# Modulation rows summed by VectorE during the conv projections instead of by TensorE in the scan

## What was changed

VectorE now makes the rows in the conv stage. For each of the four rows it takes four parts of `w_mod`, each two of the eight slices of the contracted dimension by all 1024 columns (1 MB), and adds them up with the weights `silu(c)`, one per partition; this leaves one partial sum per partition. The parts have two buffers, which lie over the low-rank inputs and the unshifted keys, values and receptances of the stage before. SyncE issues their loads between those of the projection weights. At the head of the scan TensorE multiplies the partial sums with a matrix of ones, eight products of 512 columns, and ScalarE moves them back. Nothing of the rows is left in the scan's blocks.

```diff
+    LO_AT = cut.at
     lo_w = cut(TT)
     lo_a = cut(TT)
     lo_g = cut(T)
     lora = cut(2, 2, P)
     gw = cut(P)
+    assert cut.at >= LO_AT + 2 * D
+    RAW_AT = cut.at
     kraw = cut(TT + 4)
     vraw = cut(TT + 4)
     rraw = cut(T + 2)
+    assert cut.at >= RAW_AT + 2 * D
...
+    row_weights = [arena[:, at:at + 2 * D].rearrange("p (k n) -> p k n", k=2) for at in (LO_AT, RAW_AT)]
...
-    wmr = cut(KT, 256)
-    silb = cut(KT, P)
+    cut = Cut(MOD + 2048, ARENA - 2048)
+    ones = cut(P)
+    cut = Cut(MOD + 3072, ARENA - 2048)
...
+    ROW_BANKS = [C1[0], C2[0], C1[1], C2[1]]
...
-        def row_load(p, j):
-            if p or j:
-                sp.wait_ge(modulation_rows, 4 * p + j)
-            at = p * D + 2 * D + 256 * j
-            sp.dma_start(wmr, wmod_v[:, :, at:at + 256]).then_inc(wmod_row_weights, 16)
-
         def front(p, b):
             front_loads(p, b)
             read_loads(p, b)
-            row_load(0, 0)
...
-                row_load(p, b)
...
-                row_load(p, 3)
...
-        nc.gpsimd.tensor_copy(silb, silu_col[:, :, 0:1].broadcast_to([P, KT, P])).then_inc(silu_spread, 1)
...
-        def mod_row(p, j):
-
-            act.wait_ge(modulation_rows, 4 * p + j + 1)
-            nc.scalar.activation(rows[:, p, 256 * j:256 * j + 256], C1[j % 2][:, P:P + 256], ACT.Identity).then_inc(modulation_rows_moved, 1)
+        def mod_rows():
+
+            for i in range(8):
+                act.wait_ge(modulation_rows, i + 1)
+                nc.scalar.activation(rows[:, i // 2, 512 * (i % 2):512 * (i % 2) + 512], ROW_BANKS[i % 4][:, :],
+                                     ACT.Identity).then_inc(modulation_rows_moved, 1)
 
...
+            if cp == 0 and cb == 0 and i == 0:
+                pe.wait_ge(modulation_rows_moved, 8)
...
-        def mod_row(p, j):
-
-            if p == 0 and j == 0:
-                pe.wait_ge(silu_spread, 1)
-            if p or j >= 2:
-                pe.wait_ge(modulation_rows_moved, 4 * p + j - 1)
-
-            d = j % 2
-            read = 4 * (3 * p + min(j, 2) - 1) + [1, 1, 1, 3][j]
-            copied = [8 * p - 3, 8 * p, 8 * p + 1, 8 * p + 3][j]
-            if read > 0:
-                pe.wait_ge(state_read_split[d], read)
-            if copied > 0:
-                pe.wait_ge(y_from_state[d], copied)
-            pe.wait_ge(wmod_row_weights, 64 * p + 16 * j + 16)
-            for k in range(KT):
-                m = nc.tensor.matmul(C1[j % 2][:, P:P + 256], silb[:, k, :], wmr[:, k, :], start=k == 0, stop=k == KT - 1)
-            m.then_inc(modulation_rows, 1)
+        def mod_rows():
+            pe.wait_ge(row_steps, 8 * PAIRS + 1)
+            pe.wait_ge(ones_made, 1)
+            for i in range(8):
+                if i >= 4:
+                    pe.wait_ge(modulation_rows_moved, i - 3)
+                nc.tensor.matmul(ROW_BANKS[i % 4][:, :], ones, rows[:, i // 2, 512 * (i % 2):512 * (i % 2) + 512],
+                                 start=True, stop=True).then_inc(modulation_rows, 1)
 
...
-            mod_row(p, b)
...
-                pe.wait_ge(modulation_rows_moved, 4 * p + b + 1)
...
+        def row_load(r, m):
+            sp.dma_start(row_weights[m % 2], wmod_v[:, 2 * m:2 * m + 2, bass.ds(r * D + 2 * D, D)]).then_inc(row_weights_loaded[m % 2], 16)
+
+        sp.wait_ge(aux_products, 7 * PAIRS)
+        row_load(0, 0)
+        sp.wait_ge(shifted, 3 * PAIRS)
+        row_load(0, 1)
         with sp.Fori(1, PAIRS) as q:
             for j, base in enumerate((4, 8, 0)):
                 sp.wait_ge(projections_made, 3 * (q + PAIRS) + j + 1)
                 apart(sp)
                 sp.dma_start(wring[:, j], win_v[:, :, bass.ds(base * P + q * P, P)]).then_inc(win_loaded[j], 16)
+                sp.wait_ge(row_steps, 8 * q - 8 + 2 * j + 3)
+                apart(sp)
+                row_load(q - 1 if j < 2 else q, [2, 3, 0][j])
+            sp.wait_ge(row_steps, 8 * q + 1)
+            apart(sp)
+            row_load(q, 1)
+        for m in range(2, 4):
+            sp.wait_ge(row_steps, 8 * (PAIRS - 1) + 2 * m - 1)
+            row_load(PAIRS - 1, m)
...
+        nc.gpsimd.memset(ones, 1.0).then_inc(ones_made, 1)
...
+        credit(dve, row_steps, 1)
+
+        def row_part(q, m):
+            dve.wait_ge(row_weights_loaded[m % 2], 32 * q + 16 * (m // 2) + 16)
+            for a in range(2):
+                weights, silu = row_weights[m % 2][:, a], silu_col[:, 2 * m + a, 0:1]
+                if m == 0 and a == 0:
+                    nc.vector.tensor_scalar(rows[:, q, :], weights, silu, None, ALU.mult).then_inc(row_steps, 1)
+                else:
+                    dve.wait_ge(row_steps, 8 * q + 2 * m + a + 1)
+                    nc.vector.scalar_tensor_tensor(rows[:, q, :], weights, silu, rows[:, q, :], ALU.mult, ALU.add).then_inc(row_steps, 1)
+
         with dve.Fori(0, PAIRS // 2) as qq:
             for e in range(2):
                 q = 2 * qq + e
                 banks = CONV_BANKS[e]
+                row_part(q, 0)
                 nc.vector.tensor_copy(pp[:, 0:NPAR], par[:, q, :]).then_inc(pair_params, 1)
                 dve.wait_ge(pair_params, q + 6 * PAIRS + 1)
                 dve.wait_ge(projections_evacuated, q + 3 * PAIRS + 4)
                 dve.wait_ge(projections_made, 3 * q + 3 * PAIRS + 5)
                 nc.vector.tensor_tensor(t2[:, 0:T], conv_in[e], psum[banks[1]][:, 0:T], ALU.mult).then_inc(conv_steps, 1)
+                row_part(q, 1)
                 dve.wait_ge(conv_steps, 4 * q + 9)
                 nc.vector.tensor_scalar(cs[:, 0:T], t2[:, 0:T], pp[:, CV1:CV1 + 1], None, ALU.mult).then_inc(conv_steps, 1)
                 dve.wait_ge(conv_steps, 4 * q + 10)
                 z, o = rows_of(t2[:, 0:T]), rows_of(cs[:, 0:T])
                 nc.vector.scalar_tensor_tensor(o[:, :, 1:], z[:, :, :-1], pp[:, CV0:CV0 + 1], o[:, :, 1:],
                                                ALU.mult, ALU.add).then_inc(conv_steps, 1)
+                row_part(q, 2)
                 dve.wait_ge(conv_steps, 4 * q + 11)
                 nc.vector.scalar_tensor_tensor(o[:, :, :-1], z[:, :, 1:], pp[:, CV2:CV2 + 1], o[:, :, :-1],
                                                ALU.mult, ALU.add).then_inc(conv_steps, 1)
+                row_part(q, 3)
```

More of the change, by code:

```diff
@@ L206, in _layer @@
     sub_ident = cut(SUB, SUB)
-    cut = Cut(MOD, ARENA - 2048)
-    wmr = cut(KT, 256)
-    silb = cut(KT, P)
+    cut = Cut(MOD + 2048, ARENA - 2048)
+    ones = cut(P)
+    cut = Cut(MOD + 3072, ARENA - 2048)
     rows = cut(4, D)
@@ L341, in _layer @@
     wout_loaded = [sem(f"wout_half_loaded{i}") for i in range(2)]
-    wmod_row_weights = sem("wmod_row_weights")
-    silu_spread = sem("silu_spread")
+    row_weights_loaded = [sem(f"row_weights_loaded{i}") for i in range(2)]
+    row_steps = sem("modulation_row_steps")
+    ones_made = sem("ones_made")
     modulation_rows = sem("modulation_rows")
@@ L517, in do @@
             n = 3 * p + b
-            if n:
-                row_load(p, b)
             inverses_out(p, b)
@@ L524, in do @@
                 triangles_in(*nxt)
-            if b == 2:
-                row_load(p, 3)
             if n + 2 < NBLK:
@@ L673, in front @@
             front_turned(p, b)
+            mod_rows()
         def do(p, b, nxt, chain):
@@ L693, in do @@
                 chain_copies(chain, 2, 1)
-            if b == 2:
-                mod_row(p, 3)
             if chain:
@@ L992, in do @@
             if chain:
-                if b == 2:
-                    pe.wait_ge(modulation_rows_moved, 4 * p + 4)
                 read_state(*chain, 3)
@@ L1145, in vector5 @@
         dve.wait_ge(rows_loaded, 32)
-        dve.wait_ge(modulation_rows_moved, 16)
+        dve.wait_ge(modulation_rows_moved, 8)
         nc.vector.tensor_tensor(rows.rearrange("p a b -> p (a b)"), rows.rearrange("p a b -> p (a b)"), brow[:, 0:4 * D],
@@ L1194, in tensor5 @@
         pe.wait_ge(head_norm_vector, 5)
-        pe.wait_ge(modulation_rows_moved, 16)
+        pe.wait_ge(modulation_rows_moved, 8)
         for b in range(8):
```

## What the kernel has to compute

```python
mod_lat = (silu(c) @ w_mod + b_mod)               # w_mod: 1024 x 6144
sh1, sc1, gt1, sh2, sc2, gt2 = split(mod_lat, 6)  # rows of 1024
hx = modulate(rmsnorm(x, ng[0]), sh1, sc1)
yx = token_mixer(hx, ...)    # conv group beside a two-way RWKV-7 scan, 8 heads, then w_out
x = x + gt1 * rmsnorm(yx, ng[1])
hx = modulate(rmsnorm(x, ng[2]), sh2, sc2)
x = x + gt2 * rmsnorm(peer(hx, ...), ng[3])       # 8 heads, 16 of 16384 experts each
```

## Baseline

| what | value |
|---|---|
| runs | 2460.8, 2474.92, 2465.85 us |
| profiled execution | 2459.05 us, span 2457.4 us, mean granted TensorE clock 0.902 |
| busy, share of the span | PE 78%, VectorE 58%, ScalarE 25%, GpSimd 45% |
| conv projections in the chain of waits | 271.52 us to 357.08 us, all TensorE (85.56 us, 192 matmuls) |
| scan | about 358 us to 762 us |
| L889, the modulation-row products | 256 matmul records, 59.6 us busy |
| last products (L998) of the first pair's second and third block | start at 441.17 us and 476.66 us |
| experts | from about 900 us to the end |

### One profiled run, no edit

One profiled execution on the slowest core, in us unless ns is written; L12 is line 12 of the kernel. 1 busy time (PEld: TensorE's weight loads), 2 busy tenths in 40 slices (PEclk: granted clock), 3 DMA queues, 4 the chain that ended last, 5 costly groups with the idle time before them and its releaser, 6 DMA issues.

```text
span 2457.4 us, 25147 instructions
## 1 busy us (share of the span) xinstructions
PE 1911.2 (78%) x6530; PEld 1038.3 (42%) x6530; DVE 1431.0 (58%) x3631; ACT 611.9 (25%) x1409; POOL 1106.2 (45%) x1476
## 2 busy tenths in 40 slices
PE   6997887999987878888786777765777667667667
PEld 3543447898985464343332222222232222222223
DVE  2298815787776465545545756554665556555553
ACT  3154301333324222221222121121212112212112
POOL 1100002222220045556556666666566666666664
PEclk9998998999997998999888988897889889888899
DMA  6133334545545199999989999999899999999996
GB/s 215 55 118 127 124 92 118 139 126 138 140 104 185 30 317 343 332 336 353 345 314 365 366 349 356 361 351 369 316 349 367 360 349 350 368 343 359 367 352 257
DMA packets 318281, 657.51 MB, mean 268 GB/s; under 512 B 71776, under 2 KB 172224, under 8 KB 317888
## 3 DMA queue, kind: packets, MB, share of 16 engines
q0 software_dynamic: 150336, 552.67, 59.8%
q1 hardware_dynamic: 167808, 103.36, 15.0%
HBM read 633.40 MB, written 22.54 MB: 267 GB/s over the span
## 4 chain that ended last, share of the span: by engine, by line
PE 35%; issue 20%; DVE 15%; another core or an unknown queue 14%; DMA 5%; ACT 5%; POOL 3%; SPq 2%; DVEq 0%; ACTq 0%; POOLq 0%; PEldq 0%
PE banks L1576 15%; PE banks L2061 6%; DVE arena L1558 4%; POOL arena L1284 2%; PE banks L1184 2%; PE banks L1595 2%; PE banks L1238 1%; DMA arena<-in_peer_v_dram,arena 1%; DMA arena<-in_w_mod_dram 1%; PE banks L2063 1%; PE banks L990 1%; ACT arena L1317 1%; PE banks L998 1%; PE banks L973 1%
## 5 line engine op out<-in xcount | busy, mean ns | idle before, releaser
L1576 PE MATMUL banks<-arena 128*128 128x512 f32 x2048 | 1036.6, 658 | 394.9 <-issue 216.3
L1576 PEld LDWEIGHTS banks<-arena 128*128 128x128 f32 x2048 | 409.5, 208 | 1017.7 <-issue 873.1
L1558 DVE CUSTOM_DVE_ANT_0 arena<-arena,banks 128x1024 f32<-128x1024 f32 x512 | 611.6, 1216 | 151.5 <-DMA arena<-in_peer_u_dram,arena 132.0
L1284 POOL DMA_INDIRECT arena<-in_peer_v_dram,arena x512 | 483.9, 945 | 381.2 <-issue 153.4
L1284 POOL DMA_INDIRECT arena<-in_peer_u_dram,arena x512 | 483.7, 945 | 233.6 <-issue 141.4
L1317 ACT ACTIVATE arena<-arena 128x128 f32<-128x128 f32 x512 | 189.3, 398 | 1003.0 <-remote 414.5
L2061 PE MATMUL banks<-arena 128*128 128x512 f32 x432 | 205.6, 607 | 9.1 <-PEq L401 6.2
L2061 PEld LDWEIGHTS banks<-arena 128*128 128x128 f32 x432 | 83.1, 194 | 82.7 <-issue 73.9
L607 POOL TENSOR_TENSOR arena<-arena 64x256 f32<-64x256 f32 x12 | 7.6, 632 | 232.0 <-DMA arena<-tri_scratch 232.0
L1595 PE MATMUL banks<-arena 128*128 128x384 f32 x256 | 86.7, 496 | 9.3 <-DMA arena<-in_peer_wq_dram 8.5
L1563 DVE TENSOR_TENSOR arena<-arena 128x16 f32<-128x16 f32 x32 | 5.6, 176 | 149.9 <-ACT arena L1367 97.7
(11 more groups left out here) (299 smaller groups left out, 2421.9 us busy)
## 6 DMA issues: line engine op xcount, KB each, us to landing
arena<-in_w_mod_dram SPq DMA_DIRECT2D x24, 1024.0 KB, 6.5
arena<-in_peer_wq_dram SPq DMA_DIRECT2D x32, 512.0 KB, 8.0
arena<-in_w_in_dram SPq DMA_DIRECT2D x27, 512.0 KB, 4.2
arena<-kr_scratch SPq DMA_DIRECT2D x96, 128.0 KB, 3.6
arena<-in_peer_u_dram,arena POOLq DMA_INDIRECT x512
arena<-in_peer_v_dram,arena POOLq DMA_INDIRECT x512
bk_scratch<-arena POOLq DMA_DIRECT2D x8, 768.0 KB, 3.7
kr_scratch<-arena POOLq DMA_DIRECT2D x8, 768.0 KB, 5.2
```

Source lines behind the costliest of these rows:

```text
L1284: pool.indirect_dma_start(ring[:, j % RING, :], None, table, bass.IndirectOffsetOnAxis(ap=idx[:, hi % 4, j:j + 1].bitcast(U32), axis=0)).t ...
L1558: nc.vector.tensor_tensor_reduce(u_ring[:, j % RING, :], u_ring[:, j % RING, :], h2cur, 1.0, 0.0, ALU.mult, ALU.add, acts[:, h % 2, j:j + ...
L1576: m = nc.tensor.matmul(PO[h][:, :], diag[:, j % 4], v_ring[:, j % RING, 512 * h:512 * h + 512], start=hp == 0 and j == 0, stop=hp == HEADS ...
```

## Measured

Change in run time: +0.87%.

The changed kernel takes 2484.07 us (median of 14 runs) against 2462.22 us before (14 runs): ratio 1.0087, 95% interval 1.0065 to 1.0109, so it is 16 to 27 us slower.

What follows compares the result with a forecast made beforehand. The prediction took two stages to decide, the scan and the conv projections: -22 us in the scan and +13 us in the conv stage sum to -9 us, so 2457 us, range 2441 to 2472.

Steps and rivals of the forecast that it cites:

- a conv stage 13 us longer: Conv projections: VectorE's row sums fit beside TensorE, but the order of loads does not; the scan starts some 13 us later.
- a scan some 22 us shorter: Scan: about 20 us less without the fourth row slice, perhaps 2 us more from transfers no longer colliding.
- The row products in the first two blocks of a pair: Scan: these products fill a wait of TensorE for VectorE's masks, so removing them was given nothing.
- The fourth slice of a pair: Scan: its late 1 MB load and 3.69 us of products lie on the path; removing it saves about 20 us.
- 9 from a TensorE stall: Conv stage: SyncE holds the second pair's second projection weight behind a row load; TensorE stalls about 9 us.
- 4 at the end: End of conv stage: last product waits for three row parts and a late-requested load, about 4 us later again.
- the way to the other side: Conv stage: with 8 us row loads VectorE's round trips set the pace; some 28 us later, 2472 us; slower 0.09.
- The eight spreading products: Head of the scan: TensorE's eight products, about 7 us, fall into the wait for the first inverses.
- The 2 us from transfers that no longer collide: Scan: perhaps 2 us more saved because transfers no longer collide with the 1 MB row weight loads.

## Afterwards

### Why the prediction was wrong

The forecast was 2457 us, a gain of 9 us, from a conv stage 13 us longer and a scan some 22 us shorter. The kernel became 16 to 27 us slower (ratio 1.0087). In the two profiles, from VectorE's first operation of the conv stage to the experts, the stages give 17.5 us of it: 16.0 us in the conv stage, 1.7 us until the first masks of the scan (13.6 us after the last conv product instead of 11.9), 2.6 us back in the scan, 0.7 us back behind it, and 3.0 us in the output projection and the queries. For the last no cause is shown: that stretch took 124.9 us before and 127.8 after, but 128.4 in a run that left it alone and differed from the kernel before in the scan's products only.

1. **The row products in the first two blocks of a pair were taken to be worth nothing, since they fill a wait of TensorE. This is the step that failed.** They do fill the wait, but they also keep the clock up. Without them TensorE waits 3.1 to 4.4 us in each of the scan's twelve blocks for VectorE's masks. In ten of them its granted clock then falls from 1.00 to 0.50, that is from 2.4 to 1.2 GHz, and the eight transposes behind the wait take 1.97 us instead of 1.09; the eight products after them took 3.27 us instead of 2.00 in one of these blocks. A first block of a pair grew from 28.2 to 30.5 us at a mean clock of 0.89. Three runs show the cause; the scan is given in them from the last products of its first block to those of its last, eleven steps. With eight unused products of 128x256 put back into each block of the changed kernel, the clock was 1.00, a block 28.1 us and the eleven steps 309.1 us instead of 330.2. With seven eighths of these products left out of the kernel before, it became slower, ratio 1.0064 (1.0034 to 1.0094), and the steps took 343.8 us instead of 332.8. With the row work of the conv stage left out of the changed kernel altogether, the scan stayed at 329.6 us and the time at 1.0005 of the kernel before. The page "TensorE: Matmul & The Clock Gate" of the Trainium skill says, in "Part 1: The HAM clock gate", that "the default state is throttled, and activity releases the throttle". The granted clocks of 0.50 behind the wait and of 1.00 with the filling products agree.

2. **The fourth slice of a pair was said to cost some 20 us in the scan, by its late load and its products in the chain of waits.** That was right, but only with the clock kept up: with the filling products and without the fourth slice the eleven steps were 332.8 - 309.1 = 23.7 us shorter than before. In the changed kernel the slower blocks took 21 us of it back.

3. **The conv stage was said to cost 13 us: 9 from a TensorE stall by the order of SyncE's loads, 4 at the end.** It cost 16.0 us, and the size was near in part by luck, since taking the stall away gains nothing. The stall is there (11.55 us, in the chain of waits), yet with the row loads on another queue it was gone and the stage still took 73.0 us from VectorE's first operation to the last product, because VectorE then ends last. It arrives late, as before, but can no longer catch up: it has two buffers, and each must be summed (2.6 us) and loaded again (median 6.0 us) twice per pair, 17.2 us; a pair took 18.2 us (73.0 / 4). With the same sums on data that was never loaded again, and no stall either, the stage took 58.9 us, and the time was 1.0014 of the kernel before. So the round trips suffice for the 16 us; what the stall would cost without them is not shown. They stood in the prediction as the way to the other side, put at 28 us with loads of 8 us; they were there at 16 us.

4. **The eight spreading products were said to fall into the wait for the first inverses.** They did: 9.16 us of TensorE time, and from the first masks to the first use of the inverses 31.5 us against 31.4. **The 2 us from transfers that no longer collide** were not looked at by themselves. The only transfer that is seen to have changed the path went the other way: the scan's first loads landed 1.7 us later after the conv stage's end.

So the main cause is twofold: the conv stage loses 16 us to VectorE's round trips, and the 20 us and more that the scan should have given are eaten by TensorE's clock (21 us, shown by putting products back). What is left of the scan's gain is 2.6 us. The changed kernel with the filling products measured 1.0021 (0.9983 to 1.0058) of the kernel before: no gain is seen. The conv stage still takes 16 us there, and why the other 7 us of the scan's 23.7 do not show in the time is open. No run took both causes away.

### What to carry to other kernels

Work of TensorE that stands in a wait can be worth something: here it kept the clock up for what runs behind it. Before moving such work away, look at the length of the wait that it fills, at what runs right behind it, and at the granted clock with and without such a wait elsewhere in the trace. When streamed work is added to an engine that reaches a stage late, count the round trip of a buffer (use plus load) times the uses per step, not the busy time; here 13.0 us of VectorE work per pair became 18.2 us.

### What was not expected of the hardware

In the changed kernel's scan the granted clock was 1.00 ahead of a wait of 3.84 us and 0.50 in the products behind it, in block after block; with the wait at 0.39 us, in the kernel before, it was 1.00 there. It did not fall alike each time: behind one wait of 3.06 us the transposes took the full-speed 1.09 us, and behind one of 3.85 us they took 1.23. Of 1 MB loads in the conv stage, beside the projection weights, the fastest took 4.9 us from issue to landing, the median one 6.0 and the slowest 8.2.
